# Query/key norms and gate rows of a linear attention, moved into the four sample-attention passes

## The diff under test

The normalization of query/key group q goes into pass q: ScalarE squares it after the compressed branch's exponential, TensorE sums it after the turned probabilities are copied out and before the value products, ScalarE takes the root then, and VectorE takes reciprocal and product after the softmax scaling. One buffer for squares and one for roots serve all four groups. The gate rows' exponential, logarithm and exponential of `alog` go into passes 0 to 2 on ScalarE, and the decay rows and their running sums into pass 3 on VectorE; the exponential of `alog` is computed three times over, once in each of passes 0 to 2, after the root.

```diff
+        sq_qk, rs_qk = (work[:, 1056 * i:1056 * (i + 1)].rearrange("p (t n) -> p t n", t=4) for i in range(2))
...
                 pe.wait_ge(S["r_imp"], q + 1)
+                if q:
+                    pe.wait_ge(S["hn_std"], q)
...
                 z_part(q, 24, 28)
                 pe.wait_ge(S["r_evac"], q + 1)
+                pe.wait_ge(S["hn_sq"], q + 1)
+                for t in range(4):
+                    mm = pe.matmul(bank[4 + t][:, 0:NT], ones[:], sq_qk[:, t, :], start=True, stop=True)
+                mm.then_inc(S["hn_sum"], 1)
                 pe.wait_ge(cache_full[1], 16 * 2 * PAGES * (q + 1))
...
-            for n in range(5, 9):
-                if n == 5:
-                    pe.wait_ge(S["r_out"], 4)
-                head_sum(n, 4)
-
+            pe.wait_ge(S["r_out"], 4)
             pe.wait_ge(S["hn_std"], 4)
             pe.wait_ge(S["g_rows"], 2)
...
+            pe.wait_ge(S["proj_evac"], T_END + 4)
             project(0, 19, T_END, 2, PAGED[0])
...
+            def gate_rows(q):
+
+                if q == 0:
+                    act.wait_ge(S["g_rows"], 1)
+                    act.activation(rows2[:, 1, :], rows2[:, 1, :], ACT.Exp).then_inc(S["act_step"], 1)
+                if q == 1:
+                    act.wait_ge(S["act_step"], 1)
+                    act.activation(rows2[:, 1, :], rows2[:, 1, :], ACT.Ln, bias=ones[0:H, 0:1]).then_inc(S["g_scaled"], 1)
+                if q < 3:
+                    if q:
+                        act.wait_ge(S["alog_exp"], q)
+                    act.activation(alog[:], par("alog")[0:H, :], ACT.Exp).then_inc(S["alog_exp"], 1)
+
             for q in range(4):
...
+                if q:
+                    act.wait_ge(S["hn_sum"], q)
+                act.activation(sq_qk, PR[:, T_DNQ + 4 * q:T_DNQ + 4 * q + 4, :], ACT.Square).then_inc(S["hn_sq"], 1)
                 act.wait_ge(S["r_max"], q + 1)
...
                 act.activation(PTS[:, 12, :], bank[7][:, 0:P], ACT.Copy).then_inc(S["r_evac"], 1)
+                act.wait_ge(S["hn_sum"], q + 1)
+                if q:
+                    act.wait_ge(S["hn_done"], q)
+                act.activation(rs_qk, psum[:, 4:8, 0:NT], ACT.Sqrt, bias=epst[:], scale=1.0).then_inc(S["hn_std"], 1)
+                gate_rows(q)
                 act.wait_ge(slot_used[1], 17 + q)
...
-            act.wait_ge(S["g_rows"], 1)
-            act.activation(rows2[:, 1, :], rows2[:, 1, :], ACT.Exp).then_inc(S["act_step"], 1)
-            act.activation(alog[:], par("alog")[0:H, :], ACT.Exp)
-            act.wait_ge(S["act_step"], 1)
-            act.activation(rows2[:, 1, :], rows2[:, 1, :], ACT.Ln, bias=ones[0:H, 0:1]).then_inc(S["g_scaled"], 1)
-            for n in range(5, 9):
-                head_square(n, T_DNQ + 4 * (n - 5), 4)
-                if n > 5:
-                    head_std(n - 1, 4, 1.0)
-            head_std(8, 4, 1.0)
-
+
+            act.wait_ge(S["proj_evac"], T_END + 4)
             act.activation(PR[:, T_Z:T_END, :], PR[:, T_Z:T_END, :], ACT.Silu).then_inc(S["z_silu"], 1)
...
                 dve.tensor_scalar(SS[:, 0:513], SS[:, 0:513], smS[:, 1, 2:3], None, ALU.mult).then_inc(S["r_norm"], 1)
...
-            for n in range(5, 9):
-                t0 = T_DNQ + 4 * (n - 5)
-                dve.wait_ge(S["hn_std"], n - 4)
-                r = rs[n % 2]
-                step(dve.reciprocal(r, r))
-                dve.tensor_tensor(PR[:, t0:t0 + 4, :], PR[:, t0:t0 + 4, :], r, ALU.mult).then_inc(S["hn_done"], 1)
+                if q == 3:
+                    decay_rows()
+                t0 = T_DNQ + 4 * q
+                dve.wait_ge(S["hn_std"], q + 1)
+                step(dve.reciprocal(rs_qk, rs_qk))
+                dve.tensor_tensor(PR[:, t0:t0 + 4, :], PR[:, t0:t0 + 4, :], rs_qk, ALU.mult).then_inc(S["hn_done"], 1)
```

More of the change, by code:

```diff
@@ L279, in build_program @@
             u_out r_scores r_cmpmax r_cmpexp r_imp r_impsum r_max r_exp r_norm r_turned r_evac r_oevac r_oturned
-            r_out stored g_rows g_cols g_scaled g_bcast kk_mm d_diff d_exp d_half m_moved
+            r_out stored g_rows g_cols g_scaled alog_exp g_bcast kk_mm d_diff d_exp d_half m_moved
             t_ready t_moved t_zero t_mm t_evac lv_c lv_y lv_ye lv_z lv_u lv_t lv_te vk_tok delta_ready
@@ L1860, in _, with decay_rows @@
                 dve.tensor_scalar(s[:, 256:256 + n], s[:, 256:256 + n], f[:, 2:3], None, ALU.mult).then_inc(S["u_norm"], 1)
+            dve.wait_ge(S["small_evac"], 3)
+            step(dve.tensor_scalar(rowsG[:], rowsG[:], par("dt")[0:H, :], None, ALU.add))
+            step(dve.tensor_scalar(rows2[:, 0, :], rowsG[:], -1.0, None, ALU.mult))
+            dve.tensor_tensor(rows2[:, 1, :], rows2[:, 0, :], rowsG[:], ALU.min).then_inc(S["g_rows"], 1)
+            def decay_rows():
+                dve.wait_ge(S["g_scaled"], 1)
+                dve.wait_ge(S["alog_exp"], 3)
+                step(dve.scalar_tensor_tensor(rows2[:, 0, :], rowsG[:], 0.0, rows2[:, 1, :], ALU.max, ALU.add))
+                step(dve.tensor_scalar(rows2[:, 0, :], rows2[:, 0, :], alog[:], -1.0, ALU.mult, ALU.mult))
+                dve.tensor_copy(rowsG[:, SEQ:NT], rows2[:, 0, SEQ:NT])
+                for c in range(2):
+                    r = slice(c * P, (c + 1) * P)
+                    ins = dve.tensor_tensor_scan(rowsG[:, r], ones[0:H, :], rows2[:, 0, r], 0.0, ALU.mult, ALU.add)
+                ins.then_inc(S["g_rows"], 1)
             dve.wait_ge(S["gates_in"], 16 * 12)
```

## The computation

```python
def _l2norm(x):
    xf = x.astype(F32)
    return xf * lax.rsqrt(jnp.sum(xf * xf, axis=-1, keepdims=True) + EPS)

def _deltanet(qkv, a, b, z, conv_hist, S0, P):
    ...
    q, k, v = _split_cols(y, (DN_HEADS * DN_DK, DN_HEADS * DN_DK, DN_HEADS * DN_DV))
    q = _l2norm(q.reshape(B, T, DN_HEADS, DN_DK))
    k = _l2norm(k.reshape(B, T, DN_HEADS, DN_DK))
    beta = jax.nn.sigmoid(b.astype(F32))
    g = -jnp.exp(P['dn_A_log']) * jax.nn.softplus(a.astype(F32) + P['dn_dt_bias'])
    o, S = _gated_delta(q, k, v, g, beta, S0)
    ...

o_nsa = _nsa(q, kc_all, vc_all, ks_all, vs_all, kw_all, vw_all, nsa_gate, q_off, w_off, P)
o_dn, conv_new, S_new = _deltanet(dn_qkv, dn_a, dn_b, dn_z, conv_hist, S0, P)
```

## The kernel as it stood

| what | number |
|---|---|
| time, median of three | 3093.07 us |
| span of the profiled execution | 3094.4 us |
| TensorE busy over the span | 2875.9 us (93%) |
| VectorE busy over the span | 1734.7 us (56%) |
| ScalarE busy over the span | 990.1 us (32%) |
| TensorE busy, 680 to 718 us (fourth pass) | 34.53 of 38 us, granted clock 0.96 |
| TensorE busy, 718 to 744 us | 10.15 of 26 us, granted clock 0.73 |
| TensorE busy, 744 to 769 us | 24.81 of 25 us, granted clock 0.73 |
| reciprocal of a group of four tiles, VectorE | 6.75 us, four times |
| product of a group of four tiles, VectorE | 1.26 us, four times |
| root of a group of four tiles, ScalarE | 1.14 us |

### Its profile

The page is one execution under the profiler, slowest core; times in us unless marked ns, Lnnn a source line. Parts: engine busy times, 40 slices in busy tenths (PEclk is TensorE's granted clock), DMA queues, the critical chain, the costliest instruction groups (busy, mean ns, idle before and its releaser), DMA issues.

```text
span 3094.4 us, 43200 instructions
## 1 busy us (share of the span) xinstructions
PE 2875.9 (93%) x16836; PEld 2444.4 (79%) x16836; DVE 1734.7 (56%) x2826; ACT 990.1 (32%) x1298; POOL 18.7 (1%) x21
## 2 busy tenths in 40 slices
PE   6999997887688698998999999999999999999998
PEld 3687776666576596998988888888888888888887
DVE  1365665315423533655289877776655666666665
ACT  1001014213120333333311455555333444444443
POOL 0000000000000000000000000000010000000000
PEclk9999998998796799999999999999999999999999
DMA  9877555563110678453444465656986878878884
GB/s 403 335 273 242 212 230 159 162 209 148 62 55 34 244 291 360 168 197 131 156 157 168 183 235 207 234 207 263 369 328 231 297 288 291 293 282 291 290 291 169
DMA packets 192824, 707.42 MB, mean 229 GB/s; under 512 B 21943, under 2 KB 137271, under 8 KB 156087
## 3 DMA queue, kind: packets, MB, share of 16 engines
q1 hardware_dynamic: 181030, 671.96, 58.4%
q10 hardware_dynamic: 9360, 16.85, 1.4%
q0 software_dynamic: 2304, 16.78, 1.4%
HBM read 662.82 MB, written 51.09 MB: 231 GB/s over the span
## 4 chain that ended last, share of the span: by engine, by line
PE 80%; DVE 9%; DMA 4%; SPq 4%; issue 2%; ACT 1%; DVEq 0%; ACTq 0%
PE psum L1117 13%; PE psum L1168 8%; PE psum L1167 8%; PE psum L1166 7%; PE psum L1118 6%; PE psum L1076 5%; PE psum L573 5%; PE psum L963 5%; PE psum L964 4%; PE psum L965 4%; DMA ring<-in_w_ada 2%; DVE xT L1680 2%; PE psum L1097 2%; DVE CK L1681 2%; PE psum L552 2%
## 5 line engine op out<-in xcount | busy, mean ns | idle before, releaser
L2178 DVE TENSOR_TENSOR w_lo<-ring,w_hi 128x1024 fp32r<-128x1024 f32 x464 | 545.1, 1220 | 196.0 <-ACT w_hi L1546 196.0
L1117 PE MATMUL psum<-h_both,w_hi 128*128 128x512 f32 x1664 | 593.1, 399 | 1.2 <-DVE h_both L2194 1.2
L1118 PE MATMUL psum<-h_both,w_lo 128*128 128x256 f32 x1664 | 466.0, 280 | 0.0
L1546 ACT ACTIVATE w_hi<-ring 128x1024 fp32r<-128x1024 f32 x464 | 451.8, 1045 | 32.5 <-ACT CK L1533 32.4
L1166 PE MATMUL psum<-w_hi,acts 128*128 128x512 f32 x1024 | 398.4, 389 | 0.0
L1168 PE MATMUL psum<-w_hi,acts 128*128 128x512 f32 x1024 | 398.4, 389 | 0.0
L1167 PE MATMUL psum<-w_lo,acts 128*128 128x512 f32 x1024 | 398.3, 389 | 0.0
L573 PE MATMUL psum<-hT,ring 128*128 128x264 f32 x1600 | 375.2, 396 | 6.5 <-DVE xT L1945 6.5
L1117 PEld LDWEIGHTS psum<-h_both,w_hi 128*128 128x128 f32 x1664 | 312.7, 188 | 79.4 <-issue 7.9
L573 PEld LDWEIGHTS psum<-hT,ring 128*128 128x128 f32 x1600 | 310.1, 195 | 67.3 <-DVE xT L1945 6.7
L1118 PEld LDWEIGHTS psum<-h_both,w_lo 128*128 128x128 f32 x1664 | 313.0, 188 | 0.0
(11 more groups left out here) (428 smaller groups left out, 3921.1 us busy)
## 6 DMA issues: line engine op xcount, KB each, us to landing
ring<-in_w_peer_u SPq DMA_DIRECT2D x64, 2048.0 KB, 8.1
ring<-in_w_peer_v SPq DMA_DIRECT2D x64, 2048.0 KB, 7.6
ring<-in_w_ada SPq DMA_DIRECT2D x48, 2048.0 KB, 12.6
ring<-in_w_in SPq DMA_DIRECT2D x42, 2048.0 KB, 8.5
arena<-gelu_scratch SPq DMA_DIRECT2D x64, 512.0 KB, 8.4
arena<-route_w SPq DMA_DIRECT2D x64, 512.0 KB, 9.4
ring<-in_cache_cmp SPq DMA_DIRECT2D x64, 256.0 KB, 3.5
ring<-in_cache_slc SPq DMA_DIRECT2D x128, 128.0 KB, 2.2
```

The lines of the kernel that those rows point to most:

```text
L1117: pe.matmul(out, top[:, k, c], h2_both[:, :, k, 0:SEQ], start=k == 0, stop=False)
L1118: mm = pe.matmul(out[:, SEQ:2 * SEQ], rest[:, k, c], h2_hi[:, k, 0:SEQ], start=False, stop=k == KT - 1)
L1546: act.activation(w_hi[:, s % 2, cols], ring[:, s, cols], ACT.Copy).then_inc(S["expert_hi"], 1)
L2178: dve.tensor_tensor(w_lo[:, s, cols], ring[:, s, cols], w_hi[:, s % 2, cols], ALU.subtract).then_inc(S["expert_lo"], 1)
```

## Expected

It took the kernel, where changed, as bound by a chain of dependent steps, not one engine. 26.2 us off the path less 6.2 us of sums saves 20, plus perhaps 1 or 2 from the clock: 3072 us, range 3066 to 3079.

## Measured

Change in run time: -0.84%.

The kernel after the change took 3064.79 us (median of 6 runs, 3053.88 to 3072.55), the kernel before 3090.78 us (median of 6 runs, 3079.45 to 3094.23). The ratio is 0.9916, 95% interval 0.9893 to 0.9939: 26.0 us less by the medians, 19 to 33 us by the interval. The two profiled executions lie at the ends of that scatter: the one before spans 3094.4 us, more than any of its six timed runs, and the one after 3052.1 us, the quickest of its six.

The account below looks back on a forecast made before the run.

Parts of the forecast that it names:

- The main cause: Behind the fourth sample-attention pass, TensorE is held until the last root at 744.11 us; taking this off the path saves 26.2 us.
- The work did fit into the passes: Within each pass, reciprocal and product (about 8 us) fit VectorE's 22.83 us idle; root, table loads, gate operations fit ScalarE's 10.43.
- The strongest way to a slower kernel: ScalarE's table loads and roots delay every pass's value copies some 6 us; 32 us added against 26, about 3099 us; slower 0.02.
- the clock behind the wait: At the next projection, TensorE arrives without the long idle that leaves its granted clock at 0.73; maybe 1 or 2 us more.
- the price left on the path: Ahead of the value products, four column sums at 2.05 us per tile, 8.2 us, one hidden; 6.2 us remain.
- The hidden sum: Between the second and third group of scores, one of four column sums hides in TensorE's 4.61 us wait for the window load.
- The charge for the third pass: Part of the 6.2 us for column sums not hidden in the window-load wait, at 2.05 us each.

## Review

### Why the prediction was right in its cause and too small in its size

**The main cause stands as forecast.** Behind the fourth pass TensorE waited for the squares, roots and reciprocals of four groups and for the gate rows. From the last piece of projection in that pass to the first gate transpose it took 28.65 us before the change and 2.50 us after it. These 26.15 us are the main term of the 27.25 us by which the stretch in which the change acts became shorter; the median times fell by 26.0 us (3090.78 to 3064.79 us, ratio 0.9916, 0.9893 to 0.9939). The prediction read the wait as 26.2 us off the path, and it was. What set its length was VectorE: the last two roots stood 4.80 and 6.81 us for a buffer that reciprocals of 6.75 us kept.

**The work did fit into the passes.** The argument was that VectorE's 22.83 us and ScalarE's 10.43 us of idle time in a pass hold the new work. After the change 9.94 and 7.61 us were left in the passes shown (ScalarE had 5.78 us left in the tightest), and the last product ended at 707.31 us, ahead of the pass's end at 710.7 us. The strongest way to a slower kernel, table loads on ScalarE that delay every pass by 6 us, did not come about: the load of 1.28 us runs beside the column sums, and the root that follows runs beside the value products. That the load takes 1283 ns is also what the Trainium skill states ("ScalarE: Activation LUTs", What ACT_TABLE_LOAD costs), and the rows agree with 1.28 us.

**The first term that was mis-sized is the clock behind the wait, called 1 or 2 us and measured as 4.7 us.** The forecast took 26.2 us off, left 6.2 us for the sums, and added the 1 or 2 us for a projection that no longer comes behind a long idle time. The projection gave 1.26 us (17.98 to 16.72 us), as forecast. The step that failed put the gate rows' 36 small products, which stand between the wait and the projection, at nothing: they went from 7.35 to 3.92 us, 3.43 us, at a granted clock of 0.50 before and 1.00 after. That this is the clock and not the company of the other engines was shown on the kernel before: with 12 unused products of 264 columns put into the wait, and nothing moved, the rows took 4.16 us and the projection 16.42 us.

**The second is the price left on the path, 6.2 us for the column sums, which was 3.59 us.** The 2.05 us, called the price of a tile, are that of a group of four tiles; the 8.2 us for the four passes are right. Three of the four sums were charged, the fourth hidden behind the window load. The passes grew from 153.86 to 157.45 us. The hidden sum was right: that wait fell from 4.61 to 2.80 us. The charge for the third pass failed, for the clock was put at nothing there too. Behind the wait of 4.61 us the scores of that pass ran at a granted clock of 0.77 and took 10.07 us, behind 2.80 us at 1.00 and 8.44 us, so that the pass, start to start, grew by 0.34 us (39.79 to 40.13 us) rather than 2. The first pass grew by 1.36 us, 0.6 us less than its sum, since its scores happened to come at a lower clock in the trace before the change; that part is scatter. With the sums cut to 8 columns, which leaves them out of the result, the wait for the window load grew again to 5.46 us and the scores behind it took 9.85 us at 0.80.

With both terms put right the sum is 20 us forecast before the clock, 2.6 us less for the sums, 4.7 us for the clock: 27.3 us, against 27.25 us for the whole stretch in the same two traces. Of the 7.2 us between the 3072 us forecast and 3064.79 us, 4.9 us are the gain, 26.0 us where 21.1 us were forecast. The other 2.3 us are the base: 3093.07 us was the median of the three runs at hand, 3090.78 us that of six. From that base the range would have reached down to 3063.7 us and held the result; it ended at 3066 us. It was also drawn narrower than the scatter: six runs of one kernel spread over 15 to 19 us.

**The parts do not add up singly.** With the norms alone in the passes the kernel took 3077.63 us (ratio 0.9954, 0.9935 to 0.9973) and the stretch was 13.4 us shorter than before, about 17 us without the 3.7 us that its first pass lost at the lower clock. With the gate rows alone it took 3083.11 us (0.9985, 0.9966 to 1.0003, no difference clear of the noise) and the stretch was 4.6 us shorter. Whichever part stays keeps TensorE waiting (8.47 or 24.72 us from the last piece of projection to the gate transposes) and brings it to the next products at 1.2 GHz (granted clock 0.50 over the gate rows' products in both). With the norms gone, the gate rows alone cost 9.9 us, of which 3.9 us are the lower clock behind them and 1.28 us a table load that the last root makes necessary.

**What the profiled executions show beyond that is not the change, or is open.** They differ by 42.3 us. The 10.8 us ahead of the first pass are scatter: its first score comes at 561.60 us in the kernel before and at 553.07 us in the one that differs from it only by the 12 products far behind that point. The stretch from the first gate broadcast to the samples' outer products, with the same instructions everywhere, took 200.4 to 200.6 us in the three kernels with norms in the passes and 202.1 to 206.1 us in the three without. The gap opens some 135 us behind the broadcast, where the clock granted over 8.6 us was 1.00 in the first three and 0.67 to 0.78 in the others. With one trace of each, it stays open whether these 2 to 5 us belong to the change.

### What to carry to other kernels

A short chain of squares, roots and reciprocals between two big stages, which the matmul engine waits for, costs its whole length there, here 26 us; split it by tiles into an earlier stage whose engines show idle time per pass, and charge only what the bounding engine itself must do, here 2 us of sums per pass. Count the clock with it, for all that stands behind the wait and not for the next large stage alone: when the wait went entirely, the products behind it sped up by 4.7 us, and when a part of the chain stayed, most of that gain did not come. Check which waits inside the earlier stage swallow the added work, and whether the wait that shrinks also changes the speed of what follows it.

### What the runs showed of the hardware that was not expected

TensorE finished the same work ahead of the passes at 550.8 to 561.6 us in six traces. In the 8 us ahead of the first pass the granted clock was 0.50 in the two late ones (558.63 and 561.60 us) and 1.00 in the four earlier ones (550.79, 550.85, 552.61 and 553.07 us). A single trace can so misplace 8 us in a kernel of 3090 us with nothing changed ahead.

A longer wait can cost twice. In the six traces the scores of the third pass took 8.43 and 8.44 us at a granted clock of 1.00 behind waits of 2.97 and 2.80 us, and 9.85 to 10.07 us at 0.77 to 0.80 behind waits of 4.61 to 6.22 us. Behind a wait of 2.58 us in the fourth pass, the same 12 products took 2.75 us in two traces and 4.2 to 4.4 us in four.

Unused products were no loss: 7.30 us of them in a wait that existed anyway shortened what came behind by 4.75 us in the trace; the time of that single run, 3082.72 us, lies within the scatter of the kernel without them.
